# Two adaLN pairs loaded and summed ahead of the token rows, scale and shift on GpSimd, and value 3 placed behind the first queries

**Profile.** How to read it: one execution, slowest core, us unless ns; L and a number is a source line. 1 busy time by engine, 2 the same in 40 slices (tenths; PEclk the granted TensorE clock), 3 DMA queues, 4 the chain that set the end, 5 groups by cost and what they waited for, 6 DMA issues and landing times.

```text
span 575.4 us, 9032 instructions; the slowest of 8 cores (552.2 to 575.4 us)
## 1 busy us (share of the span) xinstructions
PE 540.9 (94%) x3550; PEld 511.4 (89%) x3550; DVE 347.0 (60%) x774; ACT 189.6 (33%) x386; POOL 58.5 (10%) x60
## 2 busy tenths in 40 slices
PE   2289998999999999999999999999999999999994
PEld 0268887888888999999999999999989999999994
DVE  2798838877876548899889856313563444442003
ACT  6678741110200323233222126640544232322101
POOL 0000313215125020000000000000034000000000
PEclk9979988888888888999999999999999999999998
DMA  8999874675664735683587877899887888888841
GB/s 213 338 320 328 265 250 150 177 223 156 177 181 146 243 123 177 197 247 74 187 253 221 256 238 207 236 292 279 255 252 235 269 255 264 258 258 263 259 145 42
DMA packets 37597, 128.12 MB, mean 223 GB/s; under 512 B 3966, under 2 KB 7294, under 8 KB 37427
## 3 DMA queue, kind: packets, MB, share of 16 engines
q1 hardware_dynamic: 34339, 124.83, 71.3%
q10 hardware_dynamic: 3216, 2.71, 1.5%
HBM read 124.82 MB, written 2.70 MB: 222 GB/s over the span
## 4 chain that ended last, share of the span: by engine, by line
PE 86%; DVE 6%; DMA 3%; ACT 3%; SPq 1%; issue 1%; POOL 0%; ACTq 0%; DVEq 0%
PE ps L438 85%; DMA W<-chunks 3%; PE ps L478 1%; SPq L416 1%; ACT hf L750 1%; ACT x_own L689 0%; ACT W_hi L663 0%; DVE own_diag L1086 0%; DVE K L1169 0%; DVE M L1186 0%; DVE y L1386 0%; DVE y L1385 0%; DVE part L1399 0%; SPq L428 0%; ACT L822 0%
## 5 line engine op out<-in xcount | busy, mean ns | idle before, releaser
L438 PEld LDWEIGHTS ps<-hO,W 128*128 128x128 f32 x768 | 116.6, 204 | 2.2 <-issue 1.2
L438 PE MATMUL ps<-hO,W 128*128 128x150 f32 (+1 forms) x768 | 117.7, 318 | 0.5 <-ACT sig_r L822 0.5
L438 PEld LDWEIGHTS ps<-m,W 128*128 128x128 f32 x832 | 106.8, 189 | 1.6 <-POOL m L1011 1.1
L438 PE MATMUL ps<-m,W 128*128 128x150 f32 x832 | 107.6, 290 | 0.4 <-POOL m L1011 0.4
L1240 DVE SCALAR_TENSOR_TENSOR conv_y<-u,vec,conv_y 128x150 f32<-128x150 f32 x240 | 70.2, 370 | 0.0
L438 PE MATMUL ps<-h_hi,W_hi 128*128 128x512 f32 x128 | 56.1, 438 | 3.7 <-DVE h_lo L1108 2.9
L1057 DVE SCALAR_TENSOR_TENSOR W<-W,c_row 128x1024 f32<-128x1024 f32 x48 | 59.0, 1276 | 0.7 <-DMA W<-chunks 0.7
L438 PE MATMUL ps<-h_hi,W_lo 128*128 128x512 f32 x128 | 54.5, 426 | 0.0
L438 PE MATMUL ps<-h_lo,W_hi 128*128 128x512 f32 x128 | 54.4, 425 | 0.0
L1417 DVE SCALAR_TENSOR_TENSOR cv<-ps,vec,cv 128x148 f32<-128x148 f32 x44 | 16.3, 372 | 48.9 <-ACT cv L925 48.9
L438 PE MATMUL ps<-g,W 128*128 128x148 f32 x352 | 44.5, 289 | 0.0
(11 more groups left out here) (204 smaller groups left out, 708.4 us busy)
## 6 DMA issues: line engine op xcount, KB each, us to landing
W<-chunks SPq DMA_DIRECT2D x222, 512.0 KB, 5.3
x_all<-x_seq SPq DMA_DIRECT2D x8, 512.0 KB, 11.2
out_state<-st_sb ACTq DMA_DIRECT2D x8, 256.0 KB, 3.6
tab<-tab SPq DMA_DIRECT2D x1, 1440.0 KB, 12.0
x_cols<-x_cols SPq DMA_DIRECT2D x1, 720.0 KB, 14.1
xO<-x_mid ACTq DMA_DIRECT2D x1, 600.0 KB, 13.6
x_own<-x_own SPq DMA_DIRECT2D x1, 512.0 KB, 12.4
tab<-tab SPq DMA_DIRECT2D x1, 381.0 KB, 12.8
```

Of the source, the lines that this page charges most:

```text
L438: mm = lambda out, l, r_, start, stop: pe.matmul(out, l, r_, start=start, stop=stop)
```

**Old kernel.**

- measured time, median of 2 runs: 610.47 us (579.26 and 641.68)
- time of the profiled execution: 577.2 us
- span of the profiled core (core 3): 575.4 us, mean granted clock 0.938
- cores 0 and 1: 552.9 and 554.3 us, clock 0.991 and 0.995
- cores 2 and 3: 574.9 and 575.4 us, clock 0.944 and 0.938
- cores 4 to 7: 552.2 to 554.7 us, clock 0.994 to 0.997
- busy: PE / DVE / ACT / POOL: 540.9 / 347.0 / 189.6 / 58.5 us
- share of the chain that ended last: PE / DVE / DMA / ACT: 86% / 6% / 3% / 3%
- moved by DMA: 128.12 MB, mean 223 GB/s

**Reference program.**

```python
def adaln(cond, w, b):
    return jax.nn.silu(cond.astype(jnp.float32)) @ w.astype(jnp.float32) + b.astype(jnp.float32)
...
    sh1, sc1, g1, sh2, sc2, g2 = jnp.split(mod, 6, axis=-1)
    h = rms_norm(x, n1_pre) * (1 + sc1) + sh1
    proj = h @ w_in
...
    q, k, v, g_ret, u_a, u_b, gate_ret, gate_conv = jnp.split(proj, cuts, axis=-1)
...
    if rows is not None:
        q = axial_rope(q, rows)
        k = axial_rope(k, rows)
    q = q * (RET_DK ** -0.5)
...
    o, s_f, s_b = bidirectional_retention(q, k, v, lg_f, lg_b, s_f0, s_b0)
```

**Change tried.** Of the adaLN pairs, 0 and 1 are now the first four chunks, ahead of the eight token tiles; the chunks of keys 0 and 1 follow the tokens. VectorE sums the first tile as soon as the condition's row is there and the other three before it touches the tokens. The two small operations that make shift and scale of pairs 0 to 7 move from ScalarE to GpSimd. Value 3 moves from ahead of own_rows to behind query 1, and its chunk (with the transfer of x_cols, which is issued ahead of it) moves with it; the late part of the tables is now issued ahead of that chunk too. The exponential and the scaling of head 0's decay matrix stand two places later in the order of ScalarE and VectorE.

```diff
--- before.py
+++ after.py
@@ -108,7 +108,7 @@
         JOBS += [("ada", _k), ("turn", 2 * _k), ("turn", 2 * _k + 1)]
 _ada = iter(range(KT, 3 * KT))
 _two_ada = lambda: [("ada", next(_ada)), ("ada", next(_ada))]
-JOBS += [("key", 0), ("key", 1)] + [("value", _i) for _i in range(2 * EARLY)] + [("own_rows", 0), ("key", 2), ("query", 0), ("query", 1)]
+JOBS += [("key", 0), ("key", 1)] + [("value", 0), ("value", 1), ("value", 2), ("own_rows", 0), ("key", 2), ("query", 0), ("query", 1), ("value", 3)]
 for _h in range(1, HEADS):
     if _h > 1:
         JOBS += [("key", 2 * _h)] + _two_ada()
@@ -170,7 +170,7 @@
         _add_chunks(_job, [_job])
     elif _kind == "ada":
         _add_chunks(_job, [("ada", 2 * _i), ("ada", 2 * _i + 1)])
-        if _i == 0:
+        if _i == 1:
             _held = SPLITS[:NSPLIT]
     elif _job in SPLIT_NO:
         _held = SPLITS[SPLIT_NO[_job] + NSPLIT:SPLIT_NO[_job] + NSPLIT + 1]
@@ -393,7 +393,7 @@
             return filled(job)
 
         SCORE_TILES = [range(0, 3), range(3, 6), range(6, 8)]
-        LAGS = (8, 3, 2, 1, 0, -1, -2, -3, -4)
+        LAGS = (9, 4, 3, 2, 1, 0, -1, -2, -3, -4)
 
         def walk(parts):
 
@@ -411,7 +411,7 @@
             sp.dma_start(c_in[:, :], a["cond"]).then_inc(c_in_ok, 16)
             sp.dma_start(vec[:, :], a["vec"]).then_inc(vec_in, 16)
             for c in range(N_CHUNK):
-                if c == 0:
+                if c == CHUNK_OF["key", 0]:
                     for t in range(NS):
                         sp.dma_start(x_all[:, t, :], a["x_seq"][t * P:(t + 1) * P, :]).then_inc(x_in[t], 16)
                 if c == CHUNK_OF["ada", KT - 1] + 2:
@@ -709,14 +709,6 @@
                 if s < len(SPLITS):
                     split_hi(SPLITS[s])
 
-            def ada(n):
-
-                if n < KT:
-                    act.wait_ge(ada_ok, 2 * n + 2)
-                    act.activation(sh1[:, n:n + 1], ada_cols[:, 2 * n:2 * n + 1], ACT.Identity, bias=V("adab", n))
-                    act.activation(hscale[:, n:n + 1], ada_cols[:, 2 * n + 1:2 * n + 2], ACT.Identity, bias=gain0[:, n:n + 1],
-                                   scale=V("n1pre", n)).then_inc(mod_ok, 1)
-
             def value(i):
 
                 h, e = divmod(i, 2)
@@ -946,8 +938,8 @@
                     copy(y[:, f, :], ps[:, b, 0:OUTW], scale=gain2[:, f:f + 1])
                     act.activation(terms[:, f % 2, 0, 0:OUTW], ps[:, b, 0:OUTW], ACT.Square).then_inc(free[b], 1)
 
-            parts = {("own_rows", 0): own_scale, ("turn", 0): turn, ("ada", 0): ada, ("value", 0): value,
-                     ("key", 1): lambda i: split_next(("key", i)), ("key", 0): state_decay, ("key_turn", 0): key_turn, ("query", 1): decay_exp, ("state", 0): state, ("state", 1): state_store,
+            parts = {("own_rows", 0): own_scale, ("turn", 0): turn, ("value", 0): value,
+                     ("key", 1): lambda i: split_next(("key", i)), ("key", 0): state_decay, ("key_turn", 0): key_turn, ("query", 1): lambda i: decay_exp(i) if i > 1 else None, ("query", 3): lambda i: decay_exp(i) if i == 1 else None, ("state", 0): state, ("state", 1): state_store,
                      ("glu_gate", 0): glu_gate, ("glu", 0): P_split, ("glu", 1): conv_first, ("swish", 0): swish, ("gate_ret", 0): gate("gate_ret", sig_r),
                      ("gate_conv", 0): gate_conv, ("decay_sum", 0): decay_sum, ("mix_tok", 1): lambda f: split_next(("mix_tok", f)),
                      ("mix_tok", 0): mix_tok, ("retain", 0): retain, ("gn_mean", 0): gn_square,
@@ -983,6 +975,14 @@
                 s = SPLIT_NO[job] + NSPLIT
                 if s < len(SPLITS):
                     split_lo(SPLITS[s])
+
+            def ada(n):
+
+                if n < KT:
+                    pool.wait_ge(ada_ok, 2 * n + 2)
+                    pool.tensor_tensor(sh1[:, n:n + 1], ada_cols[:, 2 * n:2 * n + 1], V("adab", n), ALU.add)
+                    pool.tensor_scalar(hscale[:, n:n + 1], ada_cols[:, 2 * n + 1:2 * n + 2], V("n1pre", n), gain0[:, n:n + 1],
+                                       ALU.mult, ALU.add).then_inc(mod_ok, 1)
 
             def score_sum(n):
 
@@ -1012,7 +1012,7 @@
                     then(pool.tensor_tensor(mo[:, :, :], mo[:, :, :], over(row_a[:, :], KT), ALU.mult))
                     pool.tensor_tensor(x1[:, :, :], mo[:, :, :], xO[:, :, :], ALU.add).then_inc(x1_ok, 1)
 
-            parts = {("key", 1): lambda i: split_next(("key", i)), ("score", 1): score_sum, ("norm", 0): norm}
+            parts = {("ada", 0): ada, ("key", 1): lambda i: split_next(("key", i)), ("score", 1): score_sum, ("norm", 0): norm}
             walk(parts)
 
         @block.vector
@@ -1029,9 +1029,20 @@
                 dve.wait_ge(dve_own, steps[0])
 
 
+            def ada_tile(tile):
+
+                x = tile // 2
+                c = CHUNK_OF["ada", x] + tile % 2
+                dve.wait_ge(*chunk_in(c))
+                w = W[c % NRAW].rearrange("p k n -> p (k n)")
+                dve.scalar_tensor_tensor(out=w, in0=w, scalar=1.0, in1=c_row[:, :], op0=ALU.mult, op1=ALU.mult,
+                                         accum_out=ada_cols[:, tile:tile + 1]).then_inc(ada_ok, 1)
+
             dec = V("dec", 0, 2 * HEADS)
             dve.wait_ge(vec_in, 16)
             dve.scalar_tensor_tensor(out=lgt[:, 0, :], in0=dec, scalar=-1.0, in1=dec, op0=ALU.mult, op1=ALU.max).then_inc(lg_arg, 1)
+            dve.wait_ge(cs_ok, 1)
+            ada_tile(0)
             dve.wait_ge(lg_exp, 1)
             e_, d_, z_, zz, p_ = (lgt[:, n, :] for n in range(1, 6))
             then(dve.tensor_scalar(d_, e_, 2.0, None, ALU.add))
@@ -1048,15 +1059,6 @@
 
             dve.scalar_tensor_tensor(out=gain0[:, :], in0=V("adab", KT, KT), scalar=1.0, in1=V("n1pre", 0, KT), op0=ALU.add, op1=ALU.mult)
 
-            def ada_tile(tile):
-
-                x = tile // 2
-                c = CHUNK_OF["ada", x] + tile % 2
-                dve.wait_ge(*chunk_in(c))
-                w = W[c % NRAW].rearrange("p k n -> p (k n)")
-                dve.scalar_tensor_tensor(out=w, in0=w, scalar=1.0, in1=c_row[:, :], op0=ALU.mult, op1=ALU.mult,
-                                         accum_out=ada_cols[:, tile:tile + 1]).then_inc(ada_ok, 1)
-
             def ada_sum(n):
 
                 for x in (n,) if n < KT else (n, n + 1):
@@ -1085,13 +1087,11 @@
                         rows, cols = (slice(0, P), slice(0, P)) if t == NS else (slice(0, OWN_REST), slice(P, WIDE))
                         dve.tensor_scalar(own_diag[rows, cols], ident[rows, rows], rst[rows, t:t + 1], None, ALU.mult).then_inc(diag_ok, 1)
 
+            for tile in range(1, 4):
+                ada_tile(tile)
             for n in range(3):
-                if n == 2:
-                    dve.wait_ge(cs_ok, 1)
-                    ada_tile(0)
                 token_means(n)
                 token_norms(n)
-            ada_tile(1)
 
             def split_lo(s):
                 dve.wait_ge(w_hi_ok, s + 1)
@@ -1106,10 +1106,7 @@
                 if half == 0:
                     dve.tensor_copy(h0[:, k, :], hf[:, n % 2, 0:P])
                 dve.tensor_tensor(h_lo[:, k, tok], hf[:, n % 2, :], Fv(h_hi[:, k, tok]), ALU.subtract).then_inc(h_lo_ok, 1)
-                if n == 0:
-                    ada_tile(2)
                 if n == 1:
-                    ada_tile(3)
                     split_lo(1)
                 if n == 2 * KT - 1:
                     token_means(3)
@@ -1427,7 +1424,7 @@
 
             parts = {("key", -1): lambda i: ada_sum(KT + 2 * i - 6) if i >= 3 else None,
                      ("ada", -3): lambda n: ada_sum(n) if 1 < n < KT else None, ("turn", 0): turn, ("ada", 3): gains, ("own_rows", 0): own_rows,
-                     ("key", 0): lambda i: key(i) if i != 2 else None, ("key", 8): lambda i: key(i) if i == 2 else None, ("query", 0): query, ("query", 2): decay_scale,
+                     ("key", 0): lambda i: key(i) if i != 2 else None, ("key", 9): lambda i: key(i) if i == 2 else None, ("query", 0): query, ("query", 2): lambda i: decay_scale(i) if i > 1 else None, ("query", 4): lambda i: decay_scale(i) if i == 1 else None,
                      ("score", 0): score, ("glu", 0): glu, ("glu", 1): glu_after, ("swish", 0): lambda _: taps(7), ("mix_tok", 0): mix_before,
                      ("gate_ret", 0): lambda i: taps(8) if i < 2 else None,
                      ("gate_conv", 0): lambda i: taps(8) if i < 2 else None, ("retain", 0): lambda i: taps((5, 5, 5, 5, 4)[i]) if i < 5 else None,
```

**Predicted.** The prediction took the chain of waits through TensorE in the first 90 us as the bound. Later key steps (+1.6 us) less value 3's gain (0.3) gave +1.3 us, 0.2% slower: 579 us, range 556 to 612.

**Outcome.** New time over old: 0.9742, so faster.

In the first comparison the changed kernel took 581.94 us in the median of 11 executions (563.28 to 585.19; the profiled one is not among them), and the kernel before 579.24 us in the median of 10 (578.64 to 641.68). The ratio reported there is 0.9742, 95% interval [0.9717, 0.9766], which reads as 2.6% faster.

A forecast was written before the change was run, and what follows sets the result against it.

The forecast's parts named there:

- GpSimd's small operations run a pair ahead and cost nothing: In the key loop: GpSimd makes the adaLN scale and shift a pair ahead, with no time added in the sum.
- the loop is TensorE's: In the key loop: TensorE already sets the time, so what ScalarE and DVE (VectorE) save inside it buys nothing.
- the tokens land about 6 us later: At the start: four weight transfers (2 MB) go ahead, so the last token tile lands about 5.8 us later, near 26 us.
- the key steps start 1.6 us later: At the second key's low part: it begins near 33.5 us instead of 31.88, adding 1.6 us.
- value 3 wins 0.3 us net: Between own_rows and head 0's scores: 2.33 us of waits and exponential delay saved, 2.02 us turned into waiting; 0.3 us won.
- a low clock before the key steps, held through them: TensorE idles longer, then seven steps of 12 matmuls run slow: 17 us more, 595 us; slower had chance 0.06.
- the level is uncertain: Whole kernel: earlier times lay 62 us apart, one die's cores 552 to 555 us, the profiled one 575; level less certain than difference.

**Why the prediction was right or wrong.**

The prediction was 579 us, range 556 to 612, 0.82 for no change. The median measured first was 581.94 us, inside the range, and like compared with like the kernel stays within 2%. Both are in part luck: 579 us is the level of an execution in which pairs of cores are slowed, as 8 of the 11 were, and the change by itself costs about 7 us where 1.3 were forecast. The direction that the first comparison reported (ratio 0.9742, over 2% faster) had a chance of 0.12. **The main cause of that reported outcome is the clock of pairs of cores, not the work that the change moves.** When a pair is granted 0.81 of the clock from about 75 to 230 us, the kernel before takes 575 to 580 us instead of 555 to 559. In the first comparison all ten of its executions took 578.6 us or more, while 3 of 11 of the changed kernel ran at full clock. Timed again on another chip, with full-clock executions of both, the changed kernel took 562.6 to 564.3 us and the one before 555.8 to 558.7: ratio 1.0114 [1.0073, 1.0154], so the change is a loss of about 7 us, 1.1%.

**The cause of those 7 us is the scale and shift on GpSimd.** Put back on ScalarE, with all else of the change kept, they bring a core at full clock (the median span of all cores with a mean clock of 0.98 or more) from 559.6 to 560.2 us down to 553.9; moved to GpSimd alone, in the kernel before, they bring it from 553.0 up to 560.4. The place of the loss is the same in both: from the low part of the second key's weights, where the key loop begins, to own_diag, VectorE's diagonal for own_rows, seven of eight cores took 40.6 us with the change and all eight 34.0 with only the scale and shift back on ScalarE; the kernel before took 34.7 to 35.9, and 41.8 to 42.4 with GpSimd's part alone.

Point by point:

- *That GpSimd's small operations run a pair ahead and cost nothing, and that the loop is TensorE's.* This is the step that failed: it put the cost of these operations at nothing, and they cost 6.6 us. No row of before had a one-column operation of GpSimd. The one that makes the scale took 2.90 us beside VectorE's adaLN sums and 0.34 us beside an idle VectorE, and ScalarE waited up to 5.3 us for it, 13.5 us in three waits on the profiled core. In the loop VectorE is busy 3.63 us for each feature tile, as the kernel with ScalarE's scale and shift shows, so there is hardly a gap; GpSimd got through only when VectorE ran dry, because ScalarE had stopped feeding it. Every second tile this loop of waits closed: two tiles took 9.57 us instead of 7.26, three times, 6.9 us in all by these two figures, 6.6 by the whole stretch (40.6 against 34.0). The Trainium skill, "SBUF — State Buffer", section "SBUF: two separate sides", states that a VectorE operation with two inputs in SBUF and a GpSimd operation that reads SBUF use a shared port pair, and that the second one blocks until the first is done. The trace agrees, and more than one VectorE instruction went ahead of the waiting operation: three, in 2.90 us.
- *That the loop was TensorE's already, so that what ScalarE and VectorE save inside it buys nothing.* True in the kernel before, but the margin was small. VectorE needs 3.63 us per tile and TensorE 3.62 (12 matmuls in 2.75 us and eight transposes in 0.87). A loop with two engines level has no room for a third engine's latency. And the saving did buy something: with the early loads and sums alone the stretch from the second key's low part to own_diag took 34.0 us instead of 34.7 to 35.9. Which wait that is, no run separates.
- *That the tokens land about 6 us later and the key steps start 1.6 us later.* Right for both: the last square moved from 20.0 to 26.1 us in the median of the eight cores, and the second key's low part from 31.7 to 33.1 (33.2 with the early loads and sums alone). But this is not what the kernel pays. With the early loads and sums alone 0.2 us of the delay were left at own_diag, and a core at full clock lost 0.4 us; the one execution without a slowed pair took 558.31 us against 555.8 to 556.5.
- *That value 3 wins 0.3 us net.* Right in mechanism: the waits of 1.30 and 1.03 us at the scores vanished, and a pause of 2.2 to 2.3 us opened ahead of own_rows. With value 3 moved alone the stretch from own_rows to the end of the scores took 22.2 us on six cores, against 23.1 to 23.2: 1.0 won where the sum had 0.3. Not foreseen was a low clock behind the pause on the other two (a mean of 0.66 over 5 us on one, whose span was 2 us above its neighbour's), which took 23.7 and 23.8 us. Over all its executions a core at full clock won 0.4 us, and the kernel's time, which is that of its slowest core, nothing: ratio 1.0023 [1.0003, 1.0042]. In the profiled execution the slowest core was another one, late from its first weights on, so the low clock is not shown to be the whole reason.
- *That a low clock before the key steps, held through them, was the strongest way to a clearly slower kernel.* It did not come: from 31 to 37 us all eight cores of the changed kernel had the full clock, while two of the kernel before (the profiled one and core 0) had 0.50 there.
- *That the level is uncertain because the cores of one die took 552 to 555 us and the profiled core 575.* Seen, and put into the range, but the slow cores were a pair, cores 2 and 3, and cores 0 and 1 of the same die took 552.9 and 554.3 us; and it was not carried to its end: the same difference could decide the verdict, if one kernel is seen with a slowed pair in each execution and the other is not. For that the chance of 0.12 was low.

Open is why some executions have a slowed pair. In five comparisons with value 3 behind the queries 26 of 45 executions were free of one, and 13 of 61 of the kernel before beside them (profiled executions counted); each of the five had the larger share (4 of 12 and 0 of 11, 3 of 6 and 1 of 11, 4 of 7 and 3 of 11, 10 of 12 and 6 of 17, 5 of 8 and 3 of 11). Without value 3's move, GpSimd alone gave 1 of 6, the early loads alone 1 of 8. A pause ahead of key 2 is not the likely cause: made by VectorE it gave 1 of 6, and with the pause filled with unused matmuls the moved value 3 still gave 10 of 12. Filling the waits at the scores (4 of 6) and moving value 3 behind them (5 of 6) could not be told apart from the kernel before, which had 9 of 11 on that chip. So value 3's place is the likeliest of the parts to matter, as a share that goes with it, and no mechanism is shown; the changed kernel with only value 3 put back was not timed. The chip counts at least as much: 0 of 11 to 9 of 11 for one and the same kernel.

**What to carry to other kernels.**

Before a small operation goes to GpSimd, look at VectorE in that stretch: if it runs without gaps, the operation waits for them, however small it is, and if another engine waits for its result, the wait feeds on itself. Compare two kernels only by cores at the same granted clock, and read the clocks of every core before a ratio of 2 or 3% is believed. Two variants of a kernel are told apart by the median span of their cores at full clock (here 553.0 against 559.6 us) even where their medians over all executions (578.1 and 564.1 us on one chip) say the reverse.

**What was unexpected of the hardware.**

- A pair of cores is slowed together. In one execution of the kernel before cores 0 and 1, in another cores 2 and 3, in others up to all four pairs had a mean clock of 0.94 or less, with 0.81 from about 75 to 230 us on cores 2 and 3 of the profiled one and 1.00 on the other six. The Trainium skill, "TensorE: Matmul & The Clock Gate", section "Seeing it yourself", states a peak-current limit that takes a whole die to 13/16 of the clock once three of its cores run dense matmuls. The level agrees (0.81); here it took pairs, left the die's other two cores at full clock, and in many executions of the same program, with all eight cores at the same work, did not come at all.
- A pause of 3.47 us ahead of a dense stretch was followed by a clock of 0.50 (1.2 GHz) over 5 us on one core, and of 0.50 to 0.67 on all eight, so that a pause 3.0 us longer cost 6 us of the kernel.
- GpSimd's one-column multiply-and-add took 0.34 us alone and 2.90 us beside a busy VectorE, which ran its two sums at 1.2 us as ever: the delay fell on GpSimd alone.
- It goes the other way too. VectorE's own_diag took 2.02 us beside GpSimd's long operation on key 2's weights (5.65 us for its two instructions) and 0.44 us once that was over, in the run with a longer pause on VectorE and on core 3 of the changed kernel. own_diag is what TensorE waits for ahead of own_rows, so some 1.6 us of what reads as VectorE's work there go with GpSimd being busy; no run moved that operation away to show it.
